# Casting the weights from DRAM to DRAM ahead of use in an eight-core transformer-layer kernel, and one order for every tile's down-projection

### What does this kernel compute?

```python
def token_mixer(u, w_in, pool_w, pool_scale, p_pool, q_norm_g, w_uq, kv_norm_g, w_uk,
                w_uv, p_mla, b_gate, w_out, cos, sin):
    z = u @ w_in
    v_pool, c_q, c_kv, k_rope, g_logit = jnp.split(z, SPLIT_POINTS, axis=-1)
    y_pool = multiscale_pool(v_pool, pool_w, pool_scale) @ p_pool
    y_mla = mla_attention(c_q, c_kv, k_rope, q_norm_g, w_uq, kv_norm_g, w_uk, w_uv,
                          cos, sin) @ p_mla          # 8 heads, chunk-causal
    g = jax.nn.sigmoid(g_logit + b_gate).reshape(B, L, N_BRANCH, D_MODEL)
    return (g[:, :, 0] * y_pool + g[:, :, 1] * y_mla) @ w_out

def conv_ffn(h, w_up, conv_w, conv_b, w_down):       # D_FF = 2816, CONV_W = 3
    a = h @ w_up
    ...
    gate, up = jnp.split(c, 2, axis=-1)              # c: a after the causal convolution
    return (jax.nn.silu(gate) * up) @ w_down

h = layer_norm(concat(meta, x), ln_in_g, ln_in_b)
t = token_mixer(h, ...)
h = layer_norm(ALPHA * h + t, ln1_g, ln1_b)
f = conv_ffn(h, w_ffn_up, ffn_conv_w, ffn_conv_b, w_ffn_down)
out = layer_norm(ALPHA * h + f, ln2_g, ln2_b)[:, N_META:]
```

### What was edited?

Only the first six units are loaded from `wts` into slots. Each of the other 52 is cast once, from `wts` straight to `wtb` in DRAM, by GpSimd transfers, of which four may be under way; `cast_weights(n)` issues them up to the n-th at fixed places of GpSimd's program. Every slot after the first six is filled by SyncE from `wtb`, in tile 0 after that unit's cast has landed. The write-backs shrink to the first six units and the two that are folded with a scale. Tile 0's down-projection takes the order of the other tiles, with their places for the next tile's attention and input norm.

```diff
+CASTS_OUT = 4
-WRITTEN_EARLY = {U_UP + jc for jc in (6, 9, 12, 15, 18, 21)}
+FROM_INPUT = (U_INB, U_INB + 1, U_INC, U_INA, U_INA + 1, U_UR)
 def from_input(key):
-    return key[0] <= write_back_at(key[2])
-def write_back_at(u):
-    return 1 if U_UP <= u < U_DN and u not in WRITTEN_EARLY else 0
+    return key[0] == 0 and key[2] in FROM_INPUT
+def written_back(key):
+    return key[0] == 0 and (key[2] in FROM_INPUT or U_PP <= key[2] < U_PM)
...
-    if i == 0:
-        dense += [("down", 0, kc, s) for kc in range(NFC - 2) for s in range(4)]
-        dense += [("down", 0, kc, s) for s in range(4) for kc in (NFC - 2, NFC - 1)]
-    for half in range(1 if i == 0 else 0, 2):
+    for half in range(2):
...
-    first, last = 442 if i == 0 else 372, len(dense) - 8
+    first, last = 372, len(dense) - 8
...
                 engine.wait_ge(*S.at(("used", before)))
-                if before[0] == write_back_at(before[2]):
+                if written_back(before):
                     engine.wait_ge(*S.at(("written", before[2])))
...
+            def cast_weights(n):
                 if not table:
                     return
-                upto = table[2]["w"].index(last_released) + 1
-                for key in table[2]["w"][seen[0]:upto]:
-                    for nxt in wbegins[key]:
-                        if from_input(nxt):
-                            load_from_input(nxt)
-                seen[0] = max(seen[0], upto)
+                for key in [key for key in table[1]["w"] if key[0] == 0 and not from_input(key)][cast[0]:n]:
+                    u = key[2]
+                    cols = UNIT_COLS.get(u, USZ)
+                    if cast[0] >= CASTS_OUT:
+                        pool.wait_ge(*S.at(("cast_number", cast[0] - CASTS_OUT)))
+                    pool.dma_start(out=wtb_d[u, :, 0:cols], in_=wts_d[u, :, 0:cols]).then_inc(
+                        *S.dma(f"weights_cast{cast[0] % CASTS_OUT}", ("cast_number", cast[0])))
+                    S.noted[("cast", u)] = S.noted[("cast_number", cast[0])]
+                    cast[0] += 1
...
+            cast_weights(2)
             if NT > 1:
                 input_norm(1, 0)
+                cast_weights(3)
                 input_norm(1, 1)
+                cast_weights(5)
                 load_x(1, 2)
                 load_x(1, 3)
-            loads_up_to((0, "w", U_INC))
             latent_sums(0)
-            loads_up_to((0, "w", U_INA + 1))
-            loads_up_to((0, "w", U_UKV))
+            cast_weights(10)
             if NT > 1:
                 store_keys(0)
-                loads_up_to((0, "w", U_G + 1))
+                cast_weights(16)
                 inverse_deviation(1, "in", 2)
...
                 for jc in range(NFC):
-                    if i < 2:
-                        loads_up_to((i, "w", U_UP + jc - 1) if jc else (i + 1, "w", U_INA + 1))
                     if i == 0:
+                        cast_weights(31 + jc)
                         halo_sums(0, jc, jc + 1)
...
             def load_weights(key):
                 u = key[2]
-                if u not in first_read:
+                if key[0] == 0:
+                    sp.wait_ge(*S.at(("cast", u)))
+                elif u not in first_read:
                     first_read.append(u)
-                    sp.wait_ge(*S.at(("written", u)))
+                    if written_back((0, "w", u)):
+                        sp.wait_ge(*S.at(("written", u)))
                 slot_free(sp, key)
```

More of the change, by code:

```diff
@@ L176, in stage_order @@
         for g in range(4):
-            marks[(456, 472, 490, 508)[g] if i == 0 else 360 + 28 * g] = [("window", g)]
+            marks[360 + 28 * g] = [("window", g)]
     if i + 2 < NT:
         for s in range(4):
-            at = (356, 392, 446, 480)[s] if i == 0 else 366 + 34 * s
+            at = 366 + 34 * s
             marks.setdefault(at, []).append(("xstat", s))
-            marks.setdefault(at + (14 if i == 0 else 8), []).append(("xnorm", s))
-            marks.setdefault(at + (20 if i == 0 else 30), []).append(("xcast", s))
+            marks.setdefault(at + 8, []).append(("xnorm", s))
+            marks.setdefault(at + 30, []).append(("xcast", s))
     out, credit, a = [], 0.0, 0
@@ L639, in period @@
                 for tok in ORDER[i]:
-                    if tok == ("down", 1 if i == 0 else 0, 0, 0):
+                    if tok == ("down", 0, 0, 0):
                         banks.start(6, 8, 6)
@@ L664, in period @@
                         half, kc, s = tok[1:]
[L665 to L669, removed]
+                        if kc == 0:
                             down_bank[s] = bank(("res2", i, s, half))
@@ L1301, in gpsimd_program @@
         def gpsimd_program(pool):
-            seen = [0]
+            cast = [0]
             def load_from_input(key):
@@ L1309, in load_from_input @@
                     *S.dma(f"first_weights_in{sl}", ("landed", key)))
-            def loads_up_to(last_released):
+            def cast_weights(n):
                 if not table:
                     return
-                upto = table[2]["w"].index(last_released) + 1
-                for key in table[2]["w"][seen[0]:upto]:
-                    for nxt in wbegins[key]:
-                        if from_input(nxt):
-                            load_from_input(nxt)
-                seen[0] = max(seen[0], upto)
+                for key in [key for key in table[1]["w"] if key[0] == 0 and not from_input(key)][cast[0]:n]:
[7 more added lines that the diff above has]
+                    cast[0] += 1
             def inverse_deviation(j, tag, s):
@@ L1419, in product @@
                     *S.up("pool_glu", ("glu", i, jc)))
[L1421 to L1433, removed]
             def store_keys(j):
@@ L1455, in gpsimd_program @@
                         load_from_input(key)
+            cast_weights(2)
             if NT > 1:
                 input_norm(1, 0)
+                cast_weights(3)
                 input_norm(1, 1)
+                cast_weights(5)
                 load_x(1, 2)
                 load_x(1, 3)
-            loads_up_to((0, "w", U_INC))
             latent_sums(0)
-            loads_up_to((0, "w", U_INA + 1))
-            loads_up_to((0, "w", U_UKV))
+            cast_weights(10)
             if NT > 1:
                 store_keys(0)
-                loads_up_to((0, "w", U_G + 1))
+                cast_weights(16)
                 inverse_deviation(1, "in", 2)
-                loads_up_to((0, "w", U_G + 2))
                 store_residual(1, 2)
-                loads_up_to((0, "w", U_G + 3))
+                cast_weights(19)
                 inverse_deviation(1, "in", 3)
-                loads_up_to((0, "w", U_G + 4))
                 store_residual(1, 3)
-            loads_up_to((0, "w", U_G + 7))
+            cast_weights(23)
             if NT > 2:
@@ L1478, in gpsimd_program @@
                 load_x(2, 1)
-            loads_up_to((0, "w", U_WO + 1))
+            cast_weights(28)
             mixer_norm(-1)
-            loads_up_to((0, "w", U_WO + 3))
             mixer_norm(0)
-            if NT > 1:
-                loads_up_to((1, "w", U_INA + 1))
+            cast_weights(30)
             for i in range(NT):
@@ L1498, in gpsimd_program @@
                         store_keys(i + 1)
-                if i < 2:
-                    loads_up_to((i, "w", U_UP + NFC - 1))
                 product(i, NFC - 1)
@@ L1503, in gpsimd_program @@
                     halo_sums(i + 1, 0, NFC)
-                if i == 0 and NT > 2:
-                    first_down(i)
                 for s in range(4):
-                    if i + 2 < NT and i > 0:
+                    if i + 2 < NT:
                         input_norm(i + 2, s)
@@ L1537, in load_weights, with write_back_unit @@
                 sp.dma_start(out=wslots[sl][:, 0:n], in_=wtb_d[u, :, 0:n]).then_inc(*S.dma(f"weights_in{sl}", ("landed", key)))
-            def write_back(n):
[L1541 to L1549, removed]
+            def write_back_unit(key):
+                u, sl = key[2], wslot[key]
+                cols = UNIT_COLS.get(u, USZ)
+                sp.dma_start(out=wtb_d[u, :, 0:cols], in_=wslots[sl][:, 0:cols]).then_inc(
+                    *S.dma(f"written_back{sl}", ("written", u)))
+            def write_back(n):
+                for key in table[1]["w"][written[0]:min(n, len(FROM_INPUT))]:
+                    sp.wait_ge(*S.at(("landed", key)))
+                    write_back_unit(key)
                 written[0] = max(written[0], n)
@@ L1578, in sync_program @@
                     write_back(table[1]["w"].index(key) + 1 + WB_AHEAD)
+                    if key in ((0, "w", U_G), (0, "w", U_G + 4)):
+                        n = (key[2] - U_G) // 4
+                        sp.wait_ge(*S.at(("folded", n, 3)))
+                        write_back_unit((0, "w", U_PP + n))
                     for nxt in wbegins[key]:
```

### What did one profiled run look like?

One profiled execution on the slowest core, in us unless ns is written; L12 is line 12 of the kernel. 1 busy time (PEld: TensorE's weight loads), 2 busy tenths in 40 slices (PEclk: granted clock), 3 DMA queues, 4 the chain that ended last, 5 costly groups with the idle time before them and its releaser, 6 DMA issues.

```text
span 2404.5 us, 38995 instructions; the slowest of 8 cores (2384.4 to 2404.5 us)
## 1 busy us (share of the span) xinstructions
PE 2176.8 (91%) x10716; PEld 1000.3 (42%) x10926; DVE 1673.9 (70%) x2140; ACT 1311.4 (55%) x2012; POOL 604.8 (25%) x910
## 2 busy tenths in 40 slices
PE   4588978979899999999999999999999999999796
PEld 2244433434344444444444444444444444444342
DVE  7656766667787878678757886478853788235685
ACT  3533636236553567347772578625788256895160
POOL 3113651124313241123202340022400134000141
PEclk9799998989899999999999999999999999999898
DMA  9786896759566345744666345563464645345442
GB/s 220 162 197 161 166 223 170 255 112 224 166 190 227 130 154 166 230 150 152 160 170 235 125 167 171 158 226 126 158 179 115 231 137 167 86 124 163 157 149 97
DMA packets 133403, 406.28 MB, mean 169 GB/s; under 512 B 15708, under 2 KB 23004, under 8 KB 133164
## 3 DMA queue, kind: packets, MB, share of 16 engines
q1 hardware_dynamic: 98288, 283.69, 37.6%
q0 software_dynamic: 31424, 113.06, 19.1%
q10 hardware_dynamic: 3488, 7.04, 1.0%
HBM read 366.30 MB, written 75.76 MB: 184 GB/s over the span
## 4 chain that ended last, share of the span: by engine, by line
PE 63%; DMA 13%; DVE 12%; issue 7%; ACT 2%; POOL 1%; DVEq 0%; another core or an unknown queue 0%; SPq 0%; ACTq 0%; POOLq 0%
PE ps L656 17%; PE ps L391 11%; PE ps L557 10%; PE ps L578 10%; PE ps L676 10%; DMA sb_wslot<-wtb 6%; DMA sb_wslot<-wts 3%; PE ps L629 3%; DVE sb_qa L1065 2%; DVE sb_cc L1203 2%; DVE sb_htm L983 2%; DMA wtb<-sb_wslot 2%; DVE sb_stat L972 1%; DVE sb_stat L973 1%; PE ps L403 1%
## 5 line engine op out<-in xcount | busy, mean ns | idle before, releaser
L656 PE MATMUL ps<-sb_hTh,sb_wslot 128*128 128x512 bf16 x2758 | 633.7, 384 | 21.1 <-DMA sb_wslot<-wts 11.7
L837 ACT ACTIVATE sb_pt<-ps 128x1024 bf16<-128x1024 f32 x576 | 573.9, 1000 | 142.7 <-PE ps L557 127.4
L676 PE MATMUL ps<-sb_wslot,sb_arena 128*128 128x512 bf16 x1357 | 458.0, 387 | 37.3 <-DMA sb_wslot<-wts 19.6
L656 PEld LDWEIGHTS ps<-sb_hTh,sb_wslot 128*128 128x128 bf16 x2816 | 275.6, 99 | 357.1 <-issue 40.1
L391 PE MATMUL ps<-sb_hTx,sb_wslot 128*128 128x512 bf16 (+1 forms) x1628 | 388.3, 383 | 33.6 <-DVE sb_cc L1022 22.2
L1203 DVE SCALAR_TENSOR_TENSOR sb_cc<-ps,sb_consts,sb_cc 128x511 f32<-128x511 f32 x352 | 262.7, 746 | 79.8 <-ACT sb_cc L878 64.7
L878 ACT ACTIVATE sb_cc<-ps,sb_consts 128x512 f32<-128x512 f32 x352 | 272.1, 778 | 77.9 <-PE ps L656 64.8
L557 PE MATMUL ps<-sb_qa,sb_kslot 96*128 96x512 bf16 x896 | 302.0, 385 | 12.2 <-ACT sb_pt L837 10.9
L1129 DVE RECIPROCAL sb_cn<-ps 64x512 f32<-64x512 f32 x56 | 188.1, 3359 | 152.8 <-PE ps L578 152.2
L1418 POOL TENSOR_TENSOR sb_arena<-sb_cc 128x512 bf16<-128x512 f32 x176 | 226.5, 1287 | 260.2 <-ACT sb_cc L886 257.9
L578 PE MATMUL ps<-sb_pt,sb_kslot 128*128 128x512 bf16 x877 | 289.8, 380 | 1.1
(11 more groups left out here) (161 smaller groups left out, 2357.7 us busy)
## 6 DMA issues: line engine op xcount, KB each, us to landing
sb_wslot<-wtb SPq DMA_DIRECT2D x362, 512.0 KB, 4.5
sb_wslot<-wts POOLq DMA_DIRECT2D x70, 512.0 KB, 9.0
wtb<-sb_wslot SPq DMA_DIRECT2D x54, 512.0 KB, 9.1
sb_kslot<-kvv SPq DMA_DIRECT2D x96, 256.0 KB, 4.9
sb_kslot<-kvk SPq DMA_DIRECT2D x96, 192.0 KB, 3.9
out<-sb_htm POOLq DMA_DIRECT2D x32, 512.0 KB, 5.7
res<-sb_xr POOLq DMA_DIRECT2D x28, 512.0 KB, 5.3
sb_htm<-res POOLq DMA_DIRECT2D x28, 512.0 KB, 7.4
```

Source lines behind the costliest of these rows:

```text
L656: ins = pe.matmul(ps[b][:, :], lhsT=wu[:, kc * 256 + br * 128:kc * 256 + (br + 1) * 128], rhs=hTh[:, kc * T:(kc + 1) * T], start=kc == 0, ...
L676: ins = pe.matmul(ps[b][:, :], lhsT=arena[:, kc * T + s * 128:kc * T + (s + 1) * 128], rhs=wd[kc // 4][:, (kc % 4) * 512:(kc % 4 + 1) * 51 ...
L837: act.activation(out=pt[k % NP][:, 0:W], in_=ps2[1 + k % 2][:, 0:W], func=AF.Exp, scale=ATTN_SCALE).then_inc(*S.up("act_exped", ("p", j, k)))
```

### How long did it take before?

| what | before |
|---|---|
| time, median of 3 runs | 2412.32 us (2409.16 to 2427.34) |
| the profiled execution | 2406.33 us; span of its slowest core 2404.5 us |
| spans of the 8 cores | 2384.4 to 2404.5 us |
| TensorE matmul busy | 2176.8 us, 91% of the span |
| VectorE / ScalarE / GpSimd busy | 1673.9 / 1311.4 / 604.8 us |
| TensorE busy in 0 to 100 us | 47.4 us |
| TensorE busy in 300 to 400 us | 79.1 us |
| TensorE busy in 900 to 1000 us | 98.2 us |
| casting loads `sb_wslot<-wts`, whole run | 74 |
| write-backs `wtb<-sb_wslot`, whole run | 58 |

### Did it help?

Slower: a run takes 3.7% more time than it did.

The change made the kernel slower: 1.0369 times the time before (95% interval 1.0298 to 1.0439). The median of its 4 runs is 2545.35 us (2497.97 to 2819.73); its two slowest runs were disturbed by a lower clock on one half of the chip, so the ratio compares the undisturbed ones, of which the fastest took 2497.97 us against 2409.16 us before. The span of the profiled execution is 2502.7 us.

What follows compares the result with a forecast made beforehand. The prediction took TensorE's matmul stream to set the pace, stopping for weights or GpSimd. Of 19.6 + 9.5 + 7.1 = 36.2 us of waits in tile 0, about 6 return: net 30 off 2412.3, so 2381 us, range 2352 to 2410.

Steps and rivals of the forecast that it cites:

- 36 us of TensorE's waits in tile 0: Tile 0's path: waits of 19.6 (down-projection), 9.5 (sums of squares) and 7.1 us (up-projection) go nearly whole.
- 6 us to come back: Tile 0: about 6 us return, from the new down order's quick run of units and plain loads that follow a cast.
- traffic hardly grows: DMA, 0 to 450 us: two main queues fill 50.3% and 25.5% of the engines; number of casts stays about the same.
- some 40 write-backs leave and some 35 plain loads come: DMA traffic, 0 to 450 us: these two changes in transfers, with the number of casts about the same.
- a plain load at 8.3 us or less: Weight slots: use and this plain load replace use, write-back and a casting load of 9.5 us.
- need 130 us of the 300 that they had: DRAM-to-DRAM casts: 52, four under way, at about 10 us each, fit within the time they have.
- 73.9 us of waits for slots: GpSimd's waits for write-backs to free slots, once 37.6 us; the change takes write-back and cast off the slot.
- The new order of tile 0's down-projection: Tile 0: takes five or six units in a quick run, as other tiles do at the price of a few microseconds.
- its 16 casts: Tile 1 loses 16 casts; named in the traffic count, with no time given for it.
- The rival that the prediction gave: Casts take twice as long or crowd out first loads; GpSimd adds 52 x 1 us; near 2445 us; slower by over 1%: 0.09.

### Why was the prediction wrong?

The prediction was 2381 us, 30 us less than before: 36 us of TensorE's waits in tile 0, for casting loads and for sums of squares, were to go and 6 us to come back. The kernel came out 3.7% slower. What failed is the step that priced the traffic: "traffic hardly grows", with casts and plain loads at the landing times of the kernel before. The waits that it counted on went only in small part (the up-projection's 7.1 us went, the down-projection's 19.6 became 15.8, the one for the sums of squares rose from 9.5 to 20.2), and 97 us of waits for plain loads came at the front, the heads of the up-projection units and the output projection.

**The main cause: tile 0 has more DMA work than its time holds.** The changed kernel moves nearly every weight of tile 0 twice before its use, a cast from DRAM to DRAM and a load from there. Up to the end of tile 1's output projection the queues of the kernel before stood as follows (0 to 484 us; queue: packets, MB, share of all 16 engines; q0 holds GpSimd's transfers, q1 mainly SyncE's):

```profile
q0 software_dynamic: 13088, 46.27, 49.0%
q1 hardware_dynamic: 13904, 42.54, 27.3%
```

and those of the changed kernel (0 to 590 us):

```profile
q0 software_dynamic: 7600, 46.27, 49.4%
q1 hardware_dynamic: 16496, 51.98, 28.3%
```

The GpSimd queue q0 moves the same 46.27 MB in both, 58 casts among them, but takes 291 us (49.4% of 590) instead of 237 us: some 1.0 us of all 16 engines more for each of the 52 casts into DRAM, if all of it is theirs (the queue also carries other transfers). The plain queue q1 has 9.4 MB more and takes 167 us instead of 132. That is 89 us of additional transfer time on the path of a tile that waits for its weights, and TensorE reaches this point 105.7 us later. The share of the DMA engines over the stretch stayed where it was, 0.80 before and 0.81 after: the stretch grew with the work. Within it they were full where the loss arose, 0.94 of 50 to 250 us after and 0.74 before (before, then after; us, busy us and count of PE, PEld, DVE, ACT, POOL, granted clock, DMA share, GB/s):

```profile
50.00:250.00 200.00, 158.52 (x1010) 75.00 (x1028) 126.10 (x218) 86.42 (x174) 44.28 (x79) 0.90 0.74 180
```

```profile
50.00:250.00 200.00, 101.74 (x658) 47.88 (x669) 77.97 (x147) 64.76 (x132) 25.05 (x42) 0.75 0.94 169
```

Over the whole stretch TensorE was busy for 380.3 us before and 390.3 after, at a mean granted clock of 0.93 and 0.85, so some 96 us of the 106 are waits, and 10 us come with the lower clock that went with them.

Two runs, each of which leaves out part of the weights, show that it is the volume. With 51 of the 52 casts cut to half their bytes and their number and places kept, the kernel took 0.9947 times the time before, and q0 178 us. With the casts whole and 46 plain loads of tile 0 cut to half, it took 1.0175 times, where the change took 1.0369. The volume is not quite all: with the halved casts the end of tile 1's output projection still came at 497.7 us, 14 us later than before, with 17 us less transfer time. That part may lie in the additional step, cast then load; no run separates it. What was not the cause: with the copy's rows set apart, so that the 32 KB pieces of the casts were gone, the kernel took 1.0311 times; with two casts in flight instead of four 1.0295; with tile 0's down-projection in the old order 1.0356. Nor does the front carry the loss by itself: with its 24 units loaded the old way the front was as quick as before (output projection of tile 0 ended at 198.6 us, 200.0 before), the casts and loads of the next stage then collided there, and the kernel took 1.0304 times.

**The count of transfers.** The prediction set "some 40 write-backs leave and some 35 plain loads come" (over 0 to 450 us). Write-backs fell from 58 to 8, but by this point 16 of the 58 had not taken place in the kernel before: it wrote only 6 of the 22 up-projection units back in tile 0. Tile 0's 52 plain loads are all in addition, so q1 grew by 9.4 MB. The 16 casts that do leave, leave in tile 1.

**A landing time is not a price that carries over.** The prediction took a plain load at 8.3 us or less and a cast at about 10 us, medians of a stretch whose DMA engines had pauses. In the changed kernel the engines had few: the plain load took 20.5 us, the cast 16.5, the first write-backs 40.6. A slot then waited 20.5 us for its plain load, no less than the 10.0 and 9.5 us of its write-back and casting load before. By the Trainium skill (DMA: Bandwidth & Descriptors, "Issuing engines are not separate DMA queues"), transfers that scalar, sync or gpsimd start all run on the same 16 DMA engines and interleave. This case's trace agrees, since SyncE's loads slowed from 8.3 to 20.5 us when GpSimd's casts ran ahead beside them.

The prediction also let 52 casts, four under way at 10 us each, need 130 us of the 300 that they had. They were issued over 407 us (30.6 to 437.6). The landing time over the number in flight left out what a cast takes of the engines: in the kernel before, the queue of the casts already held 50.3% of 450 us, 226 us of all 16, for 58 casts and its other transfers.

**The price of a cast into DRAM.** Nearly alone it costs about what one into SBUF does, by the few transfers that the traces have apart. In the kernel before, two casting loads in 231 to 250 us (queue, then issues):

```profile
q0 software_dynamic: 267, 0.99, 30.3%
...
sb_wslot<-wts POOLq DMA_DIRECT2D x2, 512.0 KB, 6.3
```

took 30.3% of 19 us for 0.99 of their 1.05 MB, so some 3.0 us of all engines for a whole one. In the changed kernel one cast in 303 to 309 us, with a small mask load,

```profile
q0 software_dynamic: 64, 0.56, 51.6%
...
wtb<-wts POOLq DMA_DIRECT2D x1, 512.0 KB, 5.2
```

took 51.6% of 6 us, 3.1 us. So the dearer cast shows only in the crowd. There it is not only the fullness of this core's engines: where they were as full in the kernel before (share 0.98, 150 to 200 us) q0 took 29.5 us for 5.25 MB, and in the changed kernel (share 0.93, 200 to 250 us) 39.7 us for 5.24 MB. Halving the plain loads didn't cheapen it (285 us of q0 after 291); halving the casts brought q0 to 178 us for 33.56 MB, 5.3 us per MB for 6.3 in the change and 5.1 before. Whether the engines hold each other up at the reads and writes of DRAM, or the cores do, no run separates. The Trainium skill (HBM Reference, "Specifications (TRN2)") states that two cores share one domain's bandwidth; all runs here had all cores at work, so none shows how much of the dearer cast comes from that.

**GpSimd's order.** It was to be freed of 73.9 us of waits for slots. It waited 76.4 us for its own earlier casts instead (at most four may be under way), and TensorE waited 20.2 us for the sums of squares in place of 9.5. With two casts in flight GpSimd waited 199.8 us and TensorE 9.5 us for the sums, and the kernel was no slower (1.0295), so GpSimd's wait for casts isn't what sets the time.

**What held.** The new order of tile 0's down-projection was harmless: 317.7 us between the ends of the output projections of tiles 0 and 1, 322.0 with the old one. Tile 1 lost its 16 casts, which the prediction named and left out of its sum, and 16 write-backs, and gained. The stretch from one output projection to the next, before and then after:

```profile
484.00:766.00 282.00, 254.85 (x1160) 115.52 (x1182) 209.59 (x258) 136.45 (x219) 79.02 (x110) 0.94 0.68 186
```

```profile
590.00:851.00 261.00, 245.68 (x1156) 112.86 (x1177) 208.51 (x256) 135.48 (x219) 68.61 (x94) 0.97 0.53 169
```

is 20 us shorter (281.7 to 261.7 us from one end of the output projection to the next), with a DMA share of 0.53 for 0.68. The rival that the prediction gave had casts that take twice as long and crowd out the first weights, then a GpSimd that holds up norms and sums. The crowding was right (a cast 16.5 us for 9.5 into a slot, a plain load 20.5 for 8.3). The hold-up through GpSimd, from which it got its 52 us and 2445 us, was not what set the time, and the loss was larger, about 2500 us.

**Open.** The 12.5 us that tiles 2 to 7 and the end add were not tested; the two spans are of different cores. Nor is it shown why the halved casts left 14 us at the end of tile 1's output projection, or why a cast into DRAM is dearer in the crowd.

### What carries over to other kernels?

Where the DMA engines are 80% busy in the mean and full in places, price a change in transfer time of all engines (a queue's share of a stretch times its length, scaled by the bytes), stage by stage up to a point that both kernels pass, and not in landing times or in counts over a window: here 89 us more of transfer time put that point, the end of tile 1's output projection, 106 us back. It is a rough price. The padded rows moved the same bytes in 484 us of transfer time instead of 458 and ended 14 us sooner, and over the changed kernel and its six variants the shift of that point and the added transfer time differ by up to 31 us. A staging copy that adds a second move before first use takes the path it was meant to relieve, even when each slot then waits for one short transfer only. Relieving the first crowded stage moves the crowd into the next unless bytes leave.

### What did the runs show of the hardware?

- A cast of a whole unit between two contiguous DRAM regions went in 16 packets of 32 KB; with 64 columns of padding per row in the copy it went in packets of a row (q0: 10734 packets for 5055 in 0 to 450 us). Beside the long packets the write-backs landed in 40.6 us, beside the short ones in 27.7; the casts themselves took 16.5 and 26.5 us, and the total hardly moved (1.0369 and 1.0311).
- One cast of 512 KB of bf16 took some 3.0 us of all 16 DMA engines into SBUF and 3.1 us into DRAM when nearly alone. With the engines full, GpSimd's queue took 5.6 us per MB with its casts into SBUF and 7.6 us with most of them into DRAM (50 us of each trace).
- With 512 KB plain loads and casts side by side, a plain load landed in 8.3 us (median) at a DMA share of 0.80 and in 20.5 us at 0.87 over 0 to 450 us; with two casts in flight instead of four it took 22.8 us.
